# The second half of a feed-forward down product: twelve chunks tile by tile instead of eight, and the first tile's transposes moved into the second tile's products

## The chip, the cores and the metric

The kernel runs on one core of a Trainium2 chip. The time is that of the device for one execution, in microseconds (us). Its engines are named as in the profile: PE (TensorE, with PEld for its weight loads), DVE (VectorE), ACT (ScalarE), POOL (GpSimd) and SP (SyncE), which only issues transfers.

## The reference

A first block (neighbourhood attention beside a gated delta rule) is followed by two layers of a second block, on 256 tokens of 1024 features. The change touches the two feed-forward parts of each layer and the layer norm behind each:

```python
def swiglu(x, w_up, w_down):
    a, b = jnp.split(x @ w_up, 2, axis=-1)
    return (jax.nn.silu(a) * b) @ w_down
...
    for i in range(DEPTH_2):
        x = layer_norm(ALPHA * x + 0.5 * swiglu(x, ffn1_up[i], ffn1_down[i]), ln1_g[i], ln1_b[i])
        mix = token_mix(x, w_in[i], ...)
        x = layer_norm(ALPHA * x + mix, ln2_g[i], ln2_b[i])
        ple = jax.nn.sigmoid(x @ w_ple_gate[i]) * (p[i] @ w_ple[i])
        x = layer_norm(ALPHA * x + 0.5 * swiglu(x, ffn2_up[i], ffn2_down[i]) + ple, ln3_g[i], ln3_b[i])
```

The hidden width is 2816, so the down product sums over 22 chunks of 128.

## The kernel before

**Layout of the work.** The 256 tokens are two tiles (t = 0, 1) of 128 partitions. A float32 product is made of three products in a rounded format: the activations and the weights are each split into a high part and a low part (`hi`, `lo`), and `split_products` issues hi*hi, hi*lo and lo*hi for one chunk of 128 features and one tile. Each is one 128x512 matmul.

**Weights.** They come from HBM as one stream of slots of 1 MB (four chunks of 512 columns), in the order in which PE uses them, into a ring of four slots. SP issues the transfer of a slot as soon as PE has released the slot four places before it. For each slot ("piece" below) ACT copies the high part (`head(upto)`, two copies), then DVE subtracts it for the low part (`part(upto)`, two subtractions). The high part of a piece takes the buffer of the piece four places before it, so it too waits for that release. `head` and `part` are calls at fixed places of each engine's program. Every engine runs its own program in the order written; the engines meet at semaphores.

**The feed-forward.** `ffn(L, f)` on PE makes eleven column blocks of the up product, then the down product in two column halves of 22 chunks. Its eleven slots are numbered 0 to 10 here. The second half uses part of slot 5 and slots 6 to 10; slot 8 holds chunks 10 to 13, slot 9 chunks 14 to 17, slot 10 chunks 18 to 21. Chunks 0 to 13 are made for both tiles in turn, and the last eight for tile 0 and then for tile 1, so that the layer norm of tile 0 can be made while PE works on tile 1. A slot is normally released when the next is taken; slot 9 is held until tile 1 has used it, slot 10 until the end.

**The seam.** What stands between one feed-forward and the product behind it is called the seam here. There are three such seams: in layer 0 from the first feed-forward to the input projection, from layer 0's second feed-forward to layer 1's first up product, and in layer 1 from the first feed-forward to the input projection. The last feed-forward of the kernel has none: the output follows. At a seam each tile goes through: `residual` on DVE (add, statistics), `norm_root` on ACT (a square root), `layer_norm` on DVE, `tile_features` on PE (eight transposes into two banks), `features_hi` on ACT, `features_lo` on DVE. The next product is a `tile_gemm`: eight chunks for tile 0, then for tile 1, out of two pieces, called A (chunks 0 to 3) and B (chunks 4 to 7); after chunk 5 of tile 0 it issues tile 1's transposes (`between`). The piece behind B is called C. The order on the engines around a seam is:

- PE: tile 0's last eight chunks, tile 1's last eight, tile 0's transposes, `tile_gemm` chunks 0 to 5 of tile 0, tile 1's transposes, the rest.
- ACT: high parts of A and B, root of tile 0, `features_hi` of tile 0, root of tile 1, high part of C, `features_hi` of tile 1.
- DVE: low part of A, residual and norm of tile 0, low part of B, residual of tile 1, `features_lo` of tile 0, norm of tile 1, low part of C, `features_lo` of tile 1.

`norm_tiles`, which writes DVE's order, also serves the seam behind the token mixer (`which == 2`), where the order stays.

Of the kernel before, what the change touches and what calls it, by code (L numbers as in the profile page):

```python
# [10 lines left out]
LAYERS = 2  # L11
FF = 2816
FK = FF // P
FB = FF // 256
# [58 lines left out]
SPLIT_FFN = 3 * FB  # L73
# [6 lines left out]
def build(nc, stream, const, const_2, par1, par2, ln_params, rpb_bands, x_in, ctx_in, positions, out):  # L80
# [8 lines left out]
    with ctx:  # L89
# [292 lines left out]
        def _(pe):  # L382
# [77 lines left out]
            def split_chunks(width=512, hold=None):  # L460


                per = SLOT // width if width == 512 else KD
                held = []

                def chunk(k):
                    if len(held) <= k // per:
                        if held and (hold is None or len(held) < hold):
                            release(SPLIT_SLOTS[held[-1]])
                        held.append(state["split"])  # L470
                        assert SPLIT_SLOTS[state["split"]] == state["slot"]
                        state["slot"] += 1
                        state["split"] += 1
                        held_half[0] = 0
                    j = held[k // per]
                    at = slice(k % per * width, (k % per + 1) * width)
                    if held_half[0] <= (at.stop - 1) // (SLOT // 2):
                        held_half[0] = (at.stop - 1) // (SLOT // 2) + 1
                        sem, before = lo_sem(j)
                        pe.wait_ge(sem, before + held_half[0])  # L480
                    hi, lo = parts(j)
                    return hi[:, at], lo[:, at]
                held_half = [0]

                def done(name=None, i=-1):
                    release(SPLIT_SLOTS[held[i]], name)
                return chunk, done
# [22 lines left out]
            def split_products(o, sem, hi, lo, t, k, wh, wl, first, last):  # L510
                at = slice(t * P, (t + 1) * P)
                mm(o, hi[:, k, at], wh, first, False)
                mm(o, hi[:, k, at], wl, False, False)
                mm(o, lo[:, k, at], wh, False, last, sem if last else None)
# [28 lines left out]
            for blk in range(4):  # L543
                w, done = chunks(KD)
# [67 lines left out]
            for k in range(KD):  # L612
                at = slice(32 * k, 32 * k + 32)
# [377 lines left out]
            def tile_features(name, ready, t):  # L991
                for b in range(2):
                    pe.wait_ge(S(ready), t + 1)
                    o, sem = open_bank((name, t, b))
                    for i in range(4):
                        k = 4 * b + i
                        tr(o[:, i * P:(i + 1) * P], xtok[:, t, k * P:(k + 1) * P], sem if i == 3 else None)

            def ffn(L, f):
                def hidden(cb):  # L1000
                    for t in range(2):
                        moved(pe, ((f"up{L}{f}", cb), t))
                    o, sem = open_bank((f"hT{L}{f}", cb))
                    for j in range(2):
                        for t in range(2):
                            tr(o[:, (2 * j + t) * P:(2 * j + t + 1) * P], hh[:, cb % 2, t, j * P:(j + 1) * P],
                               sem if j and t else None)
                for cb in range(FB):
                    if f == 1 and cb == 0 and L:
                        tile_gemm((f"up{L}{f}", cb), xT_hi, xT_lo, f"xT{L}0", lambda: tile_features(f"xT{L}0", f"x{L}0", 1))  # L1010
                    else:
                        split_gemm((f"up{L}{f}", cb), xT_hi, xT_lo, [0, 1], KD,
                                   pairs=f"xT{L}0" if f == 1 and cb == 0 else None)
                    if cb:
                        hidden(cb - 1)
                w, done = source = split_chunks(hold=FB - 1)
                split_gemm((f"down{L}{f}", 0), hfT_hi, hfT_lo, [0, 1], FK, 512, source, 0, f"hT{L}{f}",
                           lambda: hidden(FB - 1))
                outs = [open_bank(((f"down{L}{f}", 1), t)) for t in range(2)]
                tail = FK - 8  # L1020
                for k in range(tail):
                    for t, (o, sem) in enumerate(outs):
                        split_products(o, sem, hfT_hi, hfT_lo, t, k, *w(FK + k), k == 0, False)
                for t, (o, sem) in enumerate(outs):
                    for k in range(tail, FK):
                        split_products(o, sem, hfT_hi, hfT_lo, t, k, *w(FK + k), False, k == FK - 1)
                        if t == 1 and k == FK - 5:
                            done(None, FB - 2)
                done(((f"down{L}{f}", 1), 1))

            for L in range(LAYERS):
                if L == 0:
                    to_features("xT00", lambda t, k: xtok[:, t, k * P:(k + 1) * P], "x00")
                else:
                    tile_features(f"xT{L}0", f"x{L}0", 0)
                ffn(L, 1)
                tile_features(f"xT{L}1", f"x{L}1", 0)
                tile_gemm((f"in{L}", 0), xT_hi, xT_lo, f"xT{L}1", lambda: tile_features(f"xT{L}1", f"x{L}1", 1))
                for b in range(1, 4):
                    split_gemm((f"in{L}", b), xT_hi, xT_lo, [0, 1], KD)  # L1040
# [141 lines left out]
                source[1](((f"pp{L}", 1), 1))  # L1182
                tile_gemm((f"pg{L}", 0), xT_hi, xT_lo, f"xT{L}2", lambda: tile_features(f"xT{L}2", f"x{L}2", 1))
                split_gemm((f"pg{L}", 1), xT_hi, xT_lo, [0, 1], KD)
                ffn(L, 2)
            assert state["slot"] == SLOTS_1 + LAYERS * SLOTS_L, state
            for t, s in enumerate(BIAS_SLOTS):
                slot_free[s] = S("nmx"), 8 * t + 8
# [118 lines left out]
        def _(act):  # L1307
# [40 lines left out]
            def head(upto):  # L1348

                while headed[0] < upto:  # L1350
                    j = headed[0]
                    slot = SPLIT_SLOTS[j]
                    loaded(act, slot)
                    if last_user(j) is not None:
                        freed(act, SPLIT_SLOTS[last_user(j)])
                    if j == 8:
                        act.wait_ge(S("conv_act"), 12)
                    if j == 9:
                        summed(act, ("dnt", 11))
                    for i in range(2):  # L1360
                        at = (slot % RING) * SLOT + i * SLOT // 2
                        copy(parts(j)[0][:, i * SLOT // 2:(i + 1) * SLOT // 2], ring[:, at:at + SLOT // 2])\
                            .then_inc(S("w_hi_done"), 1)
                    headed[0] += 1
# [224 lines left out]
            def ffn(L, f, j, after):  # L1589

                for cb in range(FB + 1):
                    if cb < FB:
                        head(j + 2 * cb + 4)
                        for t in range(2):
                            if cb >= 2:
                                moved(act, ((f"up{L}{f}", cb - 2), t))
                            ps, _ = take(act, ((f"up{L}{f}", cb), t))
                            A(hs[:, cb % 2, t, :], ps[:, 0:256], ACT.Silu).then_inc(S(f"silu{L}{f}"), 1)  # L1598
                    if cb:
                        ps, _ = take(act, (f"hT{L}{f}", cb - 1))  # L1600
                        copy(hfT_hi[:, 2 * cb - 2:2 * cb, :], by256(ps)).then_inc(S(f"hT_hi{L}{f}"), 1)
                head(after)

            def features_hi(L, which, t):
                for b in range(2):
                    ps, _ = take(act, (f"xT{L}{which}", t, b))
                    copy(xT_hi[:, 4 * b:4 * b + 4, t * P:(t + 1) * P], by128(ps)).then_inc(S(f"xT_hi{L}{which}"), 1)

            def norm_root(L, which, t):
                root(f"var{L}{which}", t + 1, rst[:, t, 0:1], mv2[:, t, 1:2], eps_ln)  # L1610

            for L in range(LAYERS):
# [8 lines left out]
                ffn(L, 1, j1, at + 2)  # L1621
                norm_root(L, 1, 0)
                features_hi(L, 1, 0)
                norm_root(L, 1, 1)
                head(at + 3)
                features_hi(L, 1, 1)
# [106 lines left out]
                norm_root(L, 3, 0)  # L1733
                if ahead:
                    features_hi(L + 1, 0, 0)
                norm_root(L, 3, 1)
                if ahead:
                    head(j2 + SPLIT_FFN + 3)
# [4 lines left out]
        def _(dve):  # L1743
# [481 lines left out]
            def norm_tiles(L, which, name, scale, nxt, ahead):  # L2225

                residual(L, which, name, 0, 1, scale)
                layer_norm(L, which, 0)
                if nxt:
                    part(ahead - 1)  # L2230
                residual(L, which, name, 1, 1, scale)
                if nxt:
                    features_lo(*nxt, 0)
                layer_norm(L, which, 1)
                if nxt:
                    part(ahead)
                    features_lo(*nxt, 1)
# [391 lines left out]
```

## Time and profile before

| | us |
|---|---|
| median of three runs | 1789.26 |
| lowest, highest | 1786.34, 1792.15 |
| the profiled execution, its own time | 1787.02 |
| its span in the trace | 1785.2 |
| PE busy in the span | 1697.8 (95%) |
| DVE busy | 1090.6 (61%) |
| ACT busy | 828.6 (46%) |

The profile counts a matmul as busy from its start to a modelled end, and matmuls overlap, so the pitch from start to start says more than a duration does. "Idle before <- releaser" is the time for which an engine stood still and what ended it. PEclk is the granted clock of TensorE, 1.00 for the higher of its two levels. Times in the trace are counted from the start of the span.

### The profile page before, as it was taken

How to read it: one execution, taken by the hardware profiler on the slowest of the kernel's cores; microseconds unless marked ns; L12 is line 12 of the kernel's file. 1: busy time of each engine (PE TensorE's matmuls, PEld its weight loads, DVE VectorE, ACT ScalarE, POOL GpSimd, SP SyncE). 2: the span in 40 equal slices, each digit the busy share in tenths (PEclk: the TensorE clock that was granted, in tenths of full speed). 3: DMA queues.
4: the chain of work that ended last, by engine and by line, in shares of the span. 5: the costliest groups of instructions: out<-in, count | busy, mean ns of one | idle time of the engine just before them, and what ended most of it. 6: DMA issues, size and time to landing. Idle time of an engine off the chain costs nothing.

```text
span 1785.2 us, 24091 instructions
## 1 busy us (share of the span) xinstructions
PE 1697.8 (95%) x9832; PEld 1373.6 (77%) x9832; DVE 1090.6 (61%) x1618; ACT 828.6 (46%) x1208; POOL 62.3 (3%) x48
## 2 busy tenths in 40 slices
PE   7999988779999999999989999999999999899998
PEld 2878877677468887887878888788887878788886
DVE  3579576977245546555776555655556557775555
ACT  3444565535034444553635444444435546354442
POOL 0000133110000000000000000000000000000000
PEclk9999998888999999999989999999999999999999
DMA  8333421010465555543435555565555434365553
GB/s 346 142 121 116 165 72 26 26 49 1 165 243 180 181 189 185 199 156 120 163 141 212 189 182 186 204 206 186 187 191 190 169 136 155 130 224 185 182 186 118
DMA packets 41517, 285.75 MB, mean 160 GB/s; under 512 B 4416, under 2 KB 6592, under 8 KB 8000
## 3 DMA queue, kind: packets, MB, share of 16 engines
q1 hardware_dynamic: 39120, 268.61, 42.8%
q0 software_dynamic: 2288, 15.60, 2.2%
q8 instruction: 79, 1.29, 0.3%
q14 instruction: 30, 0.25, 0.0%
HBM read 283.14 MB, written 1.05 MB: 159 GB/s over the span
## 4 chain that ended last, share of the span: by engine, by line
PE 84%; DVE 9%; ACT 3%; DMA 2%; issue 1%; SPq 0%; POOL 0%; DVEq 0%; ACTq 0%; POOLq 0%
PE psum L415 80%; PE psum L418 3%; DVE arena L1757 2%; DMA ring<-stream 2%; DVE ring_lo L1763 2%; DVE cst L1757 1%; DVE arena L1760 1%; DVE cst L1763 1%; ACT cst L1321 1%; DMA arena<-stream 1%; DVE cst L1988 1%; ACT arena L1321 0%; ACT w_hi L1321 0%; ACT L1587 0%; DVE arena L2222 0%
## 5 line engine op out<-in xcount | busy, mean ns | idle before, releaser
L1763 DVE TENSOR_TENSOR ring_lo<-ring,w_hi 128x1024 fp32r<-128x1024 f32 x416 | 489.0, 1221 | 241.6 <-ACT w_hi L1321 240.3
L1321 ACT ACTIVATE w_hi<-ring 128x1024 fp32r<-128x1024 f32 x416 | 415.6, 1053 | 322.2 <-DMA ring<-stream 250.5
L415 PE MATMUL psum<-w_hi,xT_hi 128*128 128x512 f32 (+1 forms) x1184 | 466.1, 394 | 12.9 <-DVE xT_lo L1763 12.2
L415 PE MATMUL psum<-w_hi,xT_lo 128*128 128x512 f32 (+1 forms) x1184 | 461.0, 389 | 0.0
L415 PE MATMUL psum<-ring_lo,xT_hi 128*128 128x512 f32 (+1 forms) x1184 | 460.5, 389 | 0.0
L415 PEld LDWEIGHTS psum<-w_hi,xT_hi 128*128 128x128 f32 x1184 | 224.5, 190 | 59.4 <-issue 14.8
L415 PEld LDWEIGHTS psum<-w_hi,xT_lo 128*128 128x128 f32 x1184 | 224.3, 189 | 46.6
L415 PEld LDWEIGHTS psum<-ring_lo,xT_hi 128*128 128x128 f32 x1184 | 224.7, 190 | 44.0
L1757 DVE TENSOR_TENSOR arena<-psum,arena 128x256 f32<-128x256 f32 (+1 forms) x144 | 73.8, 519 | 175.8 <-ACT arena L1598 124.6
L1321 ACT ACTIVATE arena<-psum 128x512 f32<-128x512 f32 (+6 forms) x165 | 87.0, 556 | 194.9 <-PE psum L415 139.5
L415 PE MATMUL psum<-arena 32*32 32x32 f32 (+7 forms) x2088 | 143.4, 257 | 33.9 <-ACT arena L1542 7.0
L415 PEld LDWEIGHTS psum<-arena 32*32 32x32 f32 (+3 forms) x2088 | 129.2, 160 | 48.6 <-issue 34.5
L415 PE MATMUL psum<-w_hi,hfT_hi 128*128 128x512 f32 x352 | 137.7, 391 | 0.0
L415 PE MATMUL psum<-w_hi,hfT_lo 128*128 128x512 f32 x352 | 137.1, 389 | 0.0
L415 PE MATMUL psum<-ring_lo,hfT_hi 128*128 128x512 f32 x352 | 137.0, 389 | 0.0
L418 PE MATMUL psum<-cst,arena 128*128 128x128 f32 (+1 forms) x676 | 97.6, 281 | 16.9 <-DVE arena L1760 13.9
L1598 ACT ACTIVATE arena<-psum 128x256 f32<-128x256 f32 x88 | 33.6, 384 | 166.9 <-PE psum L415 166.9
L418 PEld LDWEIGHTS psum<-cst,arena 128*128 128x128 f32 (+1 forms) x676 | 81.3, 144 | 36.0 <-DVE arena L1760 15.6
L1763 DVE TENSOR_TENSOR ring_lo<-ring,w_hi_first 128x1024 fp32r<-128x1024 f32 x50 | 65.1, 1347 | 22.6 <-ACT w_hi_first L1321 22.5
L415 PEld LDWEIGHTS psum<-w_hi,hfT_lo 128*128 128x128 f32 x352 | 66.1, 188 | 13.8
L415 PEld LDWEIGHTS psum<-ring_lo,hfT_hi 128*128 128x128 f32 x352 | 66.1, 188 | 13.6
L415 PEld LDWEIGHTS psum<-w_hi,hfT_hi 128*128 128x128 f32 x352 | 66.1, 188 | 13.4
(245 smaller groups left out, 1828.6 us busy)
## 6 DMA issues: line engine op xcount, KB each, us to landing
ring<-stream SPq DMA_DIRECT2D x249, 1024.0 KB, 4.8
arena<-ln_params POOLq DMA_DIRECT2D x6, 1024.0 KB, 6.2
arena<-par POOLq DMA_DIRECT2D x2, 1858.0 KB, 9.6
arena<-stream SPq DMA_DIRECT2D x3, 1024.0 KB, 7.0
arena<-x_in POOLq DMA_DIRECT2D x2, 1024.0 KB, 8.9
ring<-rpb_bands SPq DMA_DIRECT2D x4, 512.0 KB, 6.1
cst<-const POOLq DMA_DIRECT2D x1, 1728.0 KB, 7.9
arena<-ctx_in POOLq DMA_DIRECT2D x1, 1024.0 KB, 19.1
```

The source lines that it names most:

```text
L415: owe(nc.tensor.matmul(o, lhsT, rhs, start=first, stop=last), sem)
L418: owe(nc.tensor.transpose(o, i, ident), sem)
L1321: return A(o, i, ACT.Copy)
L1598: A(hs[:, cb % 2, t, :], ps[:, 0:256], ACT.Silu).then_inc(S(f"silu{L}{f}"), 1)
L1757: return V_.tensor_tensor(o, a, b, ALU.mult)
L1760: return V_.tensor_tensor(o, a, b, ALU.add)
L1763: return V_.tensor_tensor(o, a, b, ALU.subtract)
L1988: note(V_.stream_shuffle(o, diagonal, [x // 4 * 4 + c for x in range(32)]))
```

## The change

Four edits go together. On PE the part made tile by tile grows from 8 to 12 chunks, and three slots are held (slot 8 is released only when tile 1 has used it). Tile 0's transposes are issued before the last chunk of tile 1 instead of behind it. On ACT the high part of piece B moves from ahead of tile 0's root to behind tile 0's `features_hi`. On DVE (for the norms behind a feed-forward) `features_lo` of tile 0 moves ahead of tile 1's residual, and the low part of piece C ahead of tile 1's norm; the low part of B keeps its place ahead of both.

```diff
-            def ffn(L, f):
+            def ffn(L, f, following=None):
...
-                w, done = source = split_chunks(hold=FB - 1)
+                w, done = source = split_chunks(hold=FB - 2)
...
-                tail = FK - 8
+                tail = FK - 12
...
                 for t, (o, sem) in enumerate(outs):
                     for k in range(tail, FK):
                         split_products(o, sem, hfT_hi, hfT_lo, t, k, *w(FK + k), False, k == FK - 1)
+                        if t == 1 and k == FK - 9:
+                            done(None, FB - 3)
                         if t == 1 and k == FK - 5:
                             done(None, FB - 2)
+                        if t == 1 and k == FK - 2 and following:
+                            tile_features(*following, 0)
                 done(((f"down{L}{f}", 1), 1))
...
-                else:
-                    tile_features(f"xT{L}0", f"x{L}0", 0)
-                ffn(L, 1)
-                tile_features(f"xT{L}1", f"x{L}1", 0)
+                ffn(L, 1, (f"xT{L}1", f"x{L}1"))
...
-                ffn(L, 2)
+                ffn(L, 2, (f"xT{L + 1}0", f"x{L + 1}0") if L + 1 < LAYERS else None)
...
-                head(after)
+                head(after - (f == 1 or L + 1 < LAYERS))
...
                 features_hi(L, 1, 0)
+                head(at + 2)
                 norm_root(L, 1, 1)
                 head(at + 3)
                 features_hi(L, 1, 1)
...
                     features_hi(L + 1, 0, 0)
+                    head(j2 + SPLIT_FFN + 2)
                 norm_root(L, 3, 1)
...
                 layer_norm(L, which, 0)
                 if nxt:
                     part(ahead - 1)
+                if nxt and which != 2:
+                    features_lo(*nxt, 0)
                 residual(L, which, name, 1, 1, scale)
-                if nxt:
+                if nxt and which == 2:
                     features_lo(*nxt, 0)
+                elif nxt:
+                    part(ahead)
                 layer_norm(L, which, 1)
                 if nxt:
                     part(ahead)
```

In `norm_tiles`, `part(ahead - 1)` makes the low part of piece B and `part(ahead)` that of piece C. The second `part(ahead)` then finds nothing left to do where the first has run.

## Rows read from the trace of the kernel before

**Rows 1.** The page: the span of the profiled execution.

```profile
span 1785.2 us, 24091 instructions
```

**Rows 2.** What PE waited for, 500 to 1785 us: in all, times, longest.

```profile
PE psum L415 <- DVE xT_lo L1763: 12.2, 4, 3.4
```

**Rows 3.** The chain that ended last, 600 to 1785 us: start, duration, what.

```profile
645.74 43.80 PE psum L415 x193
...
689.56 4.79 DMA ring<-stream
...
711.21 68.33 PE psum L415 x334
```

**Rows 4.** PE in order of time at the first seam: start, duration, what.

```profile
700.02 1.03 PE L418 MATMUL psum<-cst,arena 128*128 128x128 f32 x8
...
704.37 0.47 PE L415 MATMUL psum<-w_hi,xT_hi 128*128 128x512 f32 x1 [3.31 <-DVE xT_lo L1763]
...
710.17 1.04 PE L418 MATMUL psum<-cst,arena 128*128 128x128 f32 x8
```

**Rows 5.** ACT in order of time at the first seam.

```profile
688.99 2.01 ACT L1321 ACTIVATE w_hi<-ring 128x1024 fp32r<-128x1024 f32 x2 [3.55 <-DMA ring<-stream]
...
700.66 1.08 ACT L1321 ACTIVATE xT_hi<-psum 128x512 fp32r<-128x512 f32 x2 [2.67 <-PE psum L418]
...
703.78 1.99 ACT L1321 ACTIVATE w_hi<-ring 128x1024 fp32r<-128x1024 f32 x2
```

**Rows 6.** DVE in order of time at the first seam.

```profile
684.52 2.36 DVE L1763 TENSOR_TENSOR ring_lo<-ring,w_hi 128x1024 fp32r<-128x1024 f32 x2 [3.14 <-ACT w_hi L1321]
690.09 2.36 DVE L1763 TENSOR_TENSOR ring_lo<-ring,w_hi 128x1024 fp32r<-128x1024 f32 x2 [3.21 <-ACT w_hi L1321]
694.78 0.69 DVE L2204 SCALAR_TENSOR_TENSOR arena<-psum,arena 128x512 f32<-128x512 f32 x1 [2.33 <-PE psum L415]
...
699.61 2.36 DVE L1763 TENSOR_TENSOR ring_lo<-ring,w_hi 128x1024 fp32r<-128x1024 f32 x2
701.89 0.68 DVE L2204 SCALAR_TENSOR_TENSOR arena<-psum,arena 128x512 f32<-128x512 f32 x1
...
703.34 0.21 DVE L2208 BATCH_NORM_AGGREGATE small<-small 128x2 f32<-128x12 f32 x1
703.46 1.24 DVE L1763 TENSOR_TENSOR xT_lo<-psum,xT_hi 128x512 fp32r<-128x512 f32 x2
704.62 1.28 DVE L2219 SCALAR_TENSOR_TENSOR arena<-arena,small 128x1024 f32<-128x1024 f32 x1
...
706.13 1.28 DVE L2222 SCALAR_TENSOR_TENSOR arena<-arena,small 128x1024 f32<-128x1024 f32 x1
```

**Rows 7.** The line that issues the stream's slots, 672 to 712 us.

```profile
DMA to landing us min/median/max: 4.7/4.8/5.0
```

**Rows 8.** PE at the second seam: the transposes of tiles 0 and 1.

```profile
1144.91 1.03 PE L418 MATMUL psum<-cst,arena 128*128 128x128 f32 x8
...
1155.20 1.04 PE L418 MATMUL psum<-cst,arena 128*128 128x128 f32 x8
```

**Rows 9.** PE at the third seam: the transposes of tiles 0 and 1.

```profile
1336.85 1.03 PE L418 MATMUL psum<-cst,arena 128*128 128x128 f32 x8
...
1346.76 1.04 PE L418 MATMUL psum<-cst,arena 128*128 128x128 f32 x8
```

**Rows 10.** A stretch of the first seam: PE busy (x), PEclk, DMA share, GB/s.

```profile
705.80:709.21 3.41, 3.41 (x9) 0.51 0.20 34
```

**Rows 11.** PE behind a shorter stop, ahead of layer 0's output product.

```profile
834.55 0.50 PE L415 MATMUL psum<-w_hi,yT_hi 128*128 128x512 f32 x1 [1.58 <-DVE yT_lo L1763]
```

**Rows 12.** That stretch: busy of PE, PEld, DVE, ACT, POOL, then PEclk, DMA.

```profile
829.00:838.00 9.00, 7.42 (x43) 6.22 (x42) 6.12 (x17) 5.38 (x10) 0.00 (x0) 1.00 0.42 151
```

**Rows 13.** DVE in order of time at the kernel's end.

```profile
1777.64 0.69 DVE L2204 SCALAR_TENSOR_TENSOR arena<-psum,arena 128x512 f32<-128x512 f32 x1 [0.94 <-PE psum L415]
```

## The prediction

> **What bounds the kernel now.** I read the chain that ended last first. Behind 600 us it is nearly all PE: 193 products in 43.80 us, a pitch of 0.227 us, and then 68 us of PE again behind the first seam [rows 3]. It leaves PE at the seams. PE's waits name the link: four stops, 12.2 us in all, for DVE's low part of the features [rows 2]; one is 3.31 us at the first seam [rows 4]. So a seam's time is the order in which DVE and ACT come to their work. I take the first seam (700 us) in the engines' orders of time.
>
> PE ends the down product and starts tile 0's transposes at 700.02, stops, restarts at 704.37, and starts tile 1's transposes at 710.17 [rows 4]. ACT makes tile 0's high features from 700.66, 0.64 behind the transposes' start [rows 5]. DVE could follow at once, but stands in the low part of B (699.61 to 701.97) and then in tile 1's residual; it reaches `features_lo` at 703.46, and PE restarts 0.91 later [rows 4, 6]. The restart costs more than the stop: 18 products take 5.80 us against 18 x 0.227 = 4.09, because for 3.41 us the granted clock is 0.51, the lower of TensorE's two levels, 1.2 GHz and not 2.4 [rows 4, 10]. One seam thus holds some 3.3 + 1.7 = 5 us that a better order could win. That is the prize; now whether this order wins it.
>
> **Twelve chunks tile by tile.** The number of products is the same, so by itself this costs nothing on PE. Tile 0 ends 12 products earlier (12 x 0.227 = 2.72 us). Tile 1 now takes 36 x 0.227 = 8.17 us, from 691.85. Tile 0's DVE work starts as soon as A's low part is done (690.09 + 2.36 = 692.45) instead of at 694.78 [rows 6]. From there to the end of B's start it took 699.61 - 694.78 = 4.83 us, so tile 0 is normed by 697.3. Slot 10 is wanted at 691.85 - 2.72 = 689.1; its low part is done at 684.52 + 2.36 = 686.9, so it keeps 2.2 us. If this cover is gone, each us late is a us on PE.
>
> **Three slots held.** B's slot and buffer come free only when tile 1 has used slot 8: 12 products behind 691.85, at 694.6, and its transfer is issued some 0.45 later, at 695.0 (before, 24 products ahead of 694.57, at 689.1, and issued at 689.56 [rows 3]). Landing takes 4.7 to 5.0 us [rows 7]: B lands at about 699.8 instead of 694.35. Nothing on SP's queue overtakes it, and the next transfer (slot 9's release) keeps its time.
>
> **Tile 0's transposes inside tile 1's products.** They start three products earlier, at 700.02 - 0.68 = 699.34, and tile 0 was normed 2 us before, so PE does not wait. The eight cost PE what they cost before. This moves tile 0's features 0.68 us forward, no more.
>
> **ACT's order.** High features of tile 0: 699.34 + 0.64 = 699.98, for 1.08, to 701.06 [rows 5]. Only then the high part of B, 701.04 to 703.05 (the transfer has landed by then).
>
> **DVE's order.** This is what decides. DVE is through with tile 0's norm at 697.3, and its next instruction is B's low part. That starts 1.10 behind ACT's copy (690.09 - 688.99, [rows 5, 6]), at 702.15, and ends at 704.5. DVE stands still for nearly 5 us, and behind it in its queue wait `features_lo` of tile 0, tile 1's residual and everything else. That DVE doesn't pass over such work is in the rows: tile 1's residual starts at 701.89, when B's low part ends, though PE had finished that tile by 700.3 [rows 4, 6]. The Trainium skill says the same of the rule itself ("PSUM — Partial Sum Buffer", section "Engine vs sequencer instructions": "ScalarE/VectorE/GpSimdE queues are strict FIFO"); if it didn't bind here, the sum would be the gain of rival 1, and by it the sum is the loss below; the trace agrees.
>
> So `features_lo` starts at 704.4 (was 703.46), and PE restarts at 705.3 (was 704.37), having issued the same work: +0.9. The stop on PE, from about 701 to 705.3, is 4.3 us instead of 3.3.
>
> The second stop is new. Two low feature parts (704.4 to 705.6), tile 1's residual from 705.55, its statistics 1.66 later (703.34 + 0.21 - 701.89) at 707.2. ACT's root of tile 1 waits for them, and C's high part stands behind that root: it starts 0.23 behind the statistics (703.78 against 703.55), at 707.45. C's low part, now ahead of tile 1's norm, starts 1.10 later, 708.55, and ends at 710.9. The norm of tile 1 takes 706.13 + 1.28 - 704.62 = 2.79: normed at 713.65. PE starts tile 1's transposes at about 713.7 instead of 710.17. From tile 0's transposes to tile 1's the new order needs 713.7 - 699.34 = 14.4 us, whatever the clock does in between: PE has its 18 products done by 705.3 + 5.8 + 0.2 = 711.3 even at the lower clock.
>
> **The sum.** First seam: 713.7 - 710.17 = +3.55. The same 14.4 at the other two: 1144.91 - 0.68 + 14.38 = 1158.6 against 1155.20, +3.4 [rows 8]; 1336.85 - 0.68 + 14.38 = 1350.55 against 1346.76, +3.8 [rows 9]. Together +10.8. Behind each seam the chain is PE alone for 68 us [rows 3], so the delay stays. At the kernel's end nothing is won: tile 1's residual starts on the last product, at 1777.64, with DVE already idle for 0.94 [rows 13], so an earlier tile 0 shortens nothing.
>
> One cost is unseen in the trace: what the clock does after the second stop. That stop is 713.7 - 711.3 = 2.4 us (2.4 to 2.9 over the seams). Behind 3.3 us of stop the clock fell and cost 1.7 [rows 4, 10]; behind 1.58 us it stayed at 1.00 [rows 11, 12]. The bounds are 0 and 1.7 a seam, 0 and 5.1 in all. The new stop lies between those two rows, about midway; of three seams I take one with a fall, 1.7. The loss after the first stop no longer counts, since it lies inside the wait for tile 1. A gain below zero is excluded here: the wait for tile 1 doesn't shorten by PE being faster.
>
> [...]
>
> Sum: 10.8 + 1.7 = +12.5 us against the profiled execution: 1787.02 + 12.5 = 1799.5. Its span is 1785.2 [rows 1], so 1.8 lies around it and isn't touched. The median of the runs is 2.24 above the profiled one, so on it I predict 1789.26 + 12.5 = 1801.8 us.
>
> **Rivals.** (1) *Faster: DVE isn't held by B.* If B's low part were no obstacle, `features_lo` could start at 699.34 + 0.64 + 0.54 + 0.1 = 700.6, PE restart at 701.5, and the clock stay up. Tile 1's residual would run from 701.9 and its norm end at about 706.3, so its transposes start at 706.4: -3.8 a seam, 1789.26 - 11.3 = 1778. For it: the tile-0 path really is 2 us ready, and the stop is really made by DVE's order. Against it: B would have to land by about 694.5 for its copies to be made in ACT's free time, and it lands at 699.8; and the copies stand behind `features_hi` anyhow. Chance 0.07. (2) *Slower by more: the clock falls after every second stop.* +10.8 + 5.1 = +15.9, 1805.2. Chance 0.20. (3) *The delay is taken up later*, where DVE and not PE is late, ahead of the mixer's last products, or a seam's second stop is shorter than I have it: three quarters of it would have to go, leaving some +3, 1792 (it decides from -7 of the 12.5 on, where less than 5.4 is left). Against it stands the chain, PE from 711 on [rows 3]. Chance 0.08. (4) *Slots 9 and 10 come too late* for the earlier tail: a slot's landing of 5.0 instead of 4.8 doesn't use up 2.2 us; a us or two a seam more, 1806. Chance 0.03.
>
> **How the numbers follow.** The forecast itself (+10.8 to +14) has 0.62. A measurement of this kernel tells 0.3%, 5.4 us, from no change. Rivals (2) and (4) and the forecast are slower: 0.85. (3) is the same: 0.08. (1) is faster: 0.07. The range leaves out (1) and (3), 0.15, and takes in both bounds of the clock with a run's spread of some 3 us to the low side and 2 to the high: 1789.26 + 10.8 - 4 = 1796 to 1789.26 + 15.9 + 2 = 1807.
>
> **What the changed profile would show.** Right: two stops of PE at each seam, one of some 4.3 us ended by DVE `xT_lo`, one of some 2.5 us ahead of the second group of eight transposes, ended by DVE's norm of tile 1; DVE idle for nearly 5 us until ACT's `w_hi`; 14.4 us from one group of transposes to the other. B's transfer issued 5.4 us later. Wrong: DVE in `features_lo` within 2 us of the transposes' start; or PE running from the down product into `tile_gemm` without a stop; or stops before the transposes of tile 0, which would mean that tile 0's norm is late.

## The result, and the profile after

The changed kernel takes 1800.23 us (median of 20 runs, 1795.13 to 1809.39), the kernel before 1790.29 (20 runs, 1781.39 to 1803.13). The ratio is 1.0056, with a 95% interval of 1.0037 to 1.0076: slower by some 10 us. I had said 1801.8 and +12.5.

PE's waits in the changed kernel, 500 to 1800 us (line, what it waited for, us in all, times, longest), against [rows 2]:

```profile
PE psum L415 <- DVE xT_lo L1768: 14.9, 4, 4.3
...
PE psum L418 <- DVE arena L2227: 5.6, 3, 2.4
```

The wait for the low features is longer by 2.7 us over the three seams, and there is a kind of wait that wasn't there before: three times, PE's transposes (L418) wait for the last instruction of a layer norm (L2227, which was L2222). The changed kernel's PE in order of time, at the first seam, against [rows 4]:

```profile
703.04 1.03 PE L418 MATMUL psum<-cst,arena 128*128 128x128 f32 x8
...
709.02 0.60 PE L415 MATMUL psum<-w_hi,xT_hi 128*128 128x512 f32 x1 [4.25 <-DVE xT_lo L1768]
...
717.37 1.09 PE L418 MATMUL psum<-cst,arena 128*128 128x128 f32 x8 [2.38 <-DVE arena L2227]
```

Two stops, of 4.25 and 2.38 us, and 717.37 - 703.04 = 14.33 us between the two groups of transposes, where it was 10.15. Its DVE in order of time at the same seam, against [rows 6]:

```profile
699.45 1.28 DVE L2227 SCALAR_TENSOR_TENSOR arena<-arena,small 128x1024 f32<-128x1024 f32 x1
705.80 2.36 DVE L1768 TENSOR_TENSOR ring_lo<-ring,w_hi 128x1024 fp32r<-128x1024 f32 x2 [5.07 <-ACT w_hi L1324]
708.08 1.28 DVE L1768 TENSOR_TENSOR xT_lo<-psum,xT_hi 128x512 fp32r<-128x512 f32 x2
709.28 0.68 DVE L2209 SCALAR_TENSOR_TENSOR arena<-psum,arena 128x512 f32<-128x512 f32 x1
...
712.24 2.36 DVE L1768 TENSOR_TENSOR ring_lo<-ring,w_hi 128x1024 fp32r<-128x1024 f32 x2 [1.31 <-ACT w_hi L1324]
714.52 1.28 DVE L2224 SCALAR_TENSOR_TENSOR arena<-arena,small 128x1024 f32<-128x1024 f32 x1
```

Tile 0 is normed at 700.73, 2.3 us before PE comes to its transposes. Then DVE stands still for 5.07 us for B's high part, with tile 0's low features behind it in its queue; and again before tile 1's norm for C's high part. Its ACT, against [rows 5]:

```profile
703.67 1.08 ACT L1324 ACTIVATE xT_hi<-psum 128x512 fp32r<-128x512 f32 x2 [5.53 <-PE psum L418]
704.64 2.00 ACT L1324 ACTIVATE w_hi<-ring 128x1024 fp32r<-128x1024 f32 x2
710.97 0.30 ACT L1590 ACTIVATE small<-small 128x1 f32<-128x1 f32 x1 [4.32 <-DVE small L2213]
711.17 1.99 ACT L1324 ACTIVATE w_hi<-ring 128x1024 fp32r<-128x1024 f32 x2
```

ACT had idled for 5.53 us before it copied tile 0's high features, and it copied B right behind them, with no wait for the transfer. The granted clock in the 18 products between the two stops, and behind tile 1's transposes (PE busy, PEld, DVE, ACT, POOL, then PEclk), against [rows 10]:

```profile
709.02:714.80 5.78, 5.78 (x18) 4.42 (x18) 4.40 (x7) 2.19 (x3) 0.00 (x0) 0.70 0.00 0
717.37:727.00 9.63, 9.63 (x47) 8.08 (x48) 5.95 (x10) 5.99 (x8) 0.53 (x1) 1.00 0.68 221
```

The clock fell behind the first stop, as before the change, and not behind the second. It was the same at the other two seams: two stops each (4.34 and 1.36 us, 4.25 and 1.82 us), and no fall behind the second.

**A measure for the seams.** Two executions of one kernel differ by more than the change itself makes (the runs of before span 22 us). So I measure each seam inside its own trace: from the first product of the down product's uninterrupted part (645.50 in the first seam of before) to the start of the 40th product behind tile 1's transposes (719.91). It takes in both stops and what the clock does behind them. Before: 74.41, 74.56 and 74.21 us, 223.18 in all. Changed: 78.00, 78.03 and 78.01, 234.04 in all. The seams cost 10.9 us more, and the runs say 9.9. A figure of the seams comes from one execution, the profiled one.

The two profiled spans differ by 14.1 us (1799.3 and 1785.2). The other 3.2 is three pieces: +3.7 ahead of the first seam, -3.2 between the first and the second, +2.8 behind the third. No edit stands in the first two. Behind the third stands the last feed-forward with its twelve chunks, but the last 240 products of its down product take 54.5 us in both traces, so the 2.8 lies ahead of them. I take all three for the scatter of one execution, and the ten traces of this study bear that out: the first stretch takes 640.1 to 658.6 us in them, the second 366.0 to 370.6, the third 428.7 to 432.9, with no order by kernel.

### The profile page after: what moved, and what is told of

It is laid out like the page before. It is cut to its first block, busy times and chain, and to the rows that moved or that the text cites. A ratio compares the mean times of both kernels' runs of the same rounds, so it can differ in the third digit from the quotient of the medians.

```text
span 1799.3 us, 24088 instructions
## 1 busy us (share of the span) xinstructions
PE 1705.1 (95%) x9832; PEld 1378.9 (77%) x9832; DVE 1091.0 (61%) x1618; ACT 828.8 (46%) x1208; POOL 61.8 (3%) x48
## 4 chain that ended last, share of the span: by engine, by line
PE 84%; DVE 9%; ACT 3%; issue 2%; DMA 1%; SPq 0%; POOL 0%; DVEq 0%; ACTq 0%; POOLq 0%
PE psum L415 81%; PE psum L418 3%; DVE ring_lo L1768 2%; DVE arena L1762 1%; DVE cst L1762 1%; DMA ring<-stream 1%; DVE arena L1765 1%; ACT arena L1324 1%; ACT cst L1324 1%; DMA arena<-stream 1%; ACT w_hi L1324 0%; DVE cst L1768 0%; DVE cst L1993 0%; DVE arena L2227 0%; DVE arena L2224 0%
## 5 line engine op out<-in xcount | busy, mean ns | idle before, releaser
L418 PE MATMUL psum<-cst,arena 128*128 128x128 f32 (+1 forms) x676 | 98.0, 282 | 21.4 <-DVE arena L1765 13.9
L418 PEld LDWEIGHTS psum<-cst,arena 128*128 128x128 f32 (+1 forms) x676 | 81.6, 145 | 41.4 <-DVE arena L1765 15.6
```

The costliest lines, as they stand in the source:

```text
L418: owe(nc.tensor.transpose(o, i, ident), sem)
```

## The experiments

Each kernel was timed against the kernel before on the same chip. "Seams" is the measure above, less the 223.18 us of before; "runs" is the difference of the medians; the interval is that of the ratio.

| kernel | seams, us | runs, us | ratio and 95% interval |
|---|---|---|---|
| changed | +10.9 | +9.9 | 1.0056 (1.0037 to 1.0076) |
| C's low part behind tile 1's norm | +4.9 | +1.2 | 0.9999 (0.9973 to 1.0024) |
| B's low part behind tile 0's features | +13.9 | +9.2 | 1.0054 (1.0030 to 1.0078) |
| eight chunks, two slots | +11.2 | +12.4 | 1.0063 (1.0029 to 1.0097) |
| twelve chunks, three slots alone | +19.2 | +14.6 | 1.0071 (1.0041 to 1.0101) |
| before, with one swap on DVE | -4.7 | -4.2 | 0.9975 (0.9957 to 0.9992) |
| both behind, transposes early | -2.3 | +1.1 | 0.9998 (0.9969 to 1.0028) |
| the same, tile 1's one chunk later | +0.3 | +0.7 | 1.0009 (0.9987 to 1.0032) |
| transposes early alone | +7.4 | +14.8 | 1.0085 (1.0055 to 1.0116) |

The two columns don't agree everywhere. In three rows the seams' figure lies outside the interval of the runs: +4.9 against -4.8 to +4.3 (experiment 1), +19.2 against +7.3 to +18.1 (experiment 4), +7.4 against +9.8 to +20.7 (experiment 8). The seams show what an order does to PE where it acts; what it does to the kernel's time is told by the runs.

**1. C's low part back behind tile 1's norm** (the changed kernel less one of its edits):

```diff
-                elif nxt:
-                    part(ahead)
                 layer_norm(L, which, 1)
```

> The changed kernel, with the low part of piece C moved back behind tile 1's norm. Everything else as changed. My theory (DVE's order makes both stops): the first stop stays at 4.3 us a seam; tile 1 is normed some 10.8 us behind tile 0's transposes, sooner than PE has its 18 products done (about 11.7 at the lower clock), so the second stop goes. Transposes to transposes 11.7 us instead of 14.3: -2.6 a seam, -8 us on the changed kernel, some +3 on the kernel before. Rival (the second stop comes from B's late transfer or the held slots): it stays at 14.3, no gain.

The second stop is gone at all three seams. PE's waits, 600 to 1800 us, have no L2227 any more, and the first stop is untouched:

```profile
PE psum L415 <- DVE xT_lo L1768: 12.9, 3, 4.3
```

DVE goes straight from tile 1's statistics into its norm, and C follows:

```profile
710.32 0.21 DVE L2213 BATCH_NORM_AGGREGATE small<-small 128x2 f32<-128x12 f32 x1
710.57 1.28 DVE L2224 SCALAR_TENSOR_TENSOR arena<-arena,small 128x1024 f32<-128x1024 f32 x1
...
712.08 1.28 DVE L2227 SCALAR_TENSOR_TENSOR arena<-arena,small 128x1024 f32<-128x1024 f32 x1
713.40 2.36 DVE L1768 TENSOR_TENSOR ring_lo<-ring,w_hi 128x1024 fp32r<-128x1024 f32 x2
```

From transposes to transposes it takes 11.5, 12.6 and 13.0 us instead of 14.3. My theory holds for the place of the second stop; the gain is 5.9 us on the seams and not 8, since now PE sets the end of this stretch, and behind a stop of 4.3 us its 18 products took 5.5, 6.5 and 7.0 us, more of them at the lower clock than I had reckoned with. The runs' +1.2 is not told from no change. The rival (the held slots or B's late transfer make the second stop) is out: both are in this kernel.

**2. B's low part behind tile 0's low features** (the changed kernel, C as changed):

```diff
-                if nxt:
-                    part(ahead - 1)
                 if nxt and which != 2:
                     features_lo(*nxt, 0)
+                if nxt:
+                    part(ahead - 1)
```

> The changed kernel, with the low part of piece B moved behind the low features of tile 0; C's still ahead of tile 1's norm. My theory: the first stop shrinks from 4.3 to under 1 us (features start 1.3 us behind the transposes and PE restarts 2.2 behind them), yet tile 1's chain on DVE only shortens from 14.3 to some 13.2 us, so the second stop grows from 2.4 to some 6.5 us: -1.1 a seam, about +7 us on the kernel before, and up to +12 if the clock falls behind each of the longer stops. Rival (the first stop is what costs, the second is small change): closing it gives 3 us or more a seam, about the time of the kernel before or less.

PE's waits, 600 to 1800 us:

```profile
PE psum L418 <- DVE arena L2227: 19.2, 3, 6.4
...
PE psum L415 <- DVE xT_lo L1768: 1.7, 3, 0.6
```

The first stop is down from 4.3 to 0.6 us, and the second up from 2.4 to 6.4: 13.07 us from transposes to transposes at each seam, against 13.2 expected. So the first stop was B's place on DVE; and closing it alone wins nothing, as the second is where tile 1's chain ends. Behind a stop of 6.4 us the clock fell at each of the three (granted 0.70, 0.74 and 0.83 over the next 10 us), and the seams came out at +13.9, 3 us worse than the changed kernel. The runs (+9.2, interval +5.4 to +14.0) hold both figures, so they don't show these 3 us.

**3. Eight chunks tile by tile and two held slots, everything else as changed:**

```diff
-                w, done = source = split_chunks(hold=FB - 2)
+                w, done = source = split_chunks(hold=FB - 1)
...
-                tail = FK - 12
+                tail = FK - 8
...
-                        if t == 1 and k == FK - 9:
-                            done(None, FB - 3)
```

> The changed kernel with eight chunks tile by tile and two held slots, as before the change; transposes inside tile 1's products and the orders of ACT and DVE as changed. Piece B's transfer is then issued 5.4 us earlier. My theory: nothing depends on that transfer, since B's high part is copied behind tile 0's high features; tile 0 is normed just at the transposes' place (0.1 to 0.3 us late), the 14.3 us from transposes to transposes stay: the time of the changed kernel, +0 to +1 us. Rival (the held slot and the late transfer make the loss): about the time of the kernel before, or less.

Both stops stay (PE's waits, 600 to 1800 us; L2225 is the norm here):

```profile
PE psum L415 <- DVE xT_lo L1766: 12.7, 3, 4.3
...
PE psum L418 <- DVE arena L2225: 5.2, 3, 2.4
```

From transposes to transposes it takes 14.39 us, and the seams are 0.4 us longer than the changed kernel's. B's early transfer was worth nothing, nor were the 2.7 us by which twelve chunks bring tile 0 forward. Neither makes the loss: the rival is out.

**4. Twelve chunks and three slots alone**, in the kernel before (its transposes, ACT and DVE untouched):

```diff
-                w, done = source = split_chunks(hold=FB - 1)
+                w, done = source = split_chunks(hold=FB - 2)
...
-                tail = FK - 8
+                tail = FK - 12
...
+                        if t == 1 and k == FK - 9:
+                            done(None, FB - 3)
```

> The kernel before with the twelve chunks tile by tile and the three held slots alone; transposes and the orders of ACT and DVE as before the change. My theory: the held slot lands B at 699.8 instead of 694.4, and ACT, which copies B ahead of tile 0's root, gives that root some 5 us later. Tile 0 is normed at about 704.9 instead of 699.6, and PE stops ahead of tile 0's transposes for nearly 5 us and again behind them: +3.6 to +5.3 a seam, +13 us in all. Rival (the held slots are harmless, as they only bring tile 0 forward): within 3 us of the kernel before.

ACT, in order of time at its first seam:

```profile
703.83 2.00 ACT L1323 ACTIVATE w_hi<-ring 128x1024 fp32r<-128x1024 f32 x2 [8.77 <-DMA ring<-stream]
705.85 1.28 ACT L1589 ACT_TABLE_LOAD   x1
707.15 0.29 ACT L1589 ACTIVATE small<-small 128x1 f32<-128x1 f32 x1
```

ACT waits 8.77 us for B's transfer, and tile 0's root stands behind it. PE stops for 4.8 to 4.9 us ahead of tile 0's transposes and for 2.8 behind them. The held slot does cost, in this order of ACT: +19.2 on the seams and +14.6 by the runs (I had said 13). I had the stops right and the clock wrong: the 18 products behind the second stop took 7.1, 6.6 and 6.5 us, and I had allowed 4.1 to 5.8. This also shows what the change's ACT edit is for: it takes B's transfer off tile 0's path, at the price of B's copy coming late. No run takes the ACT edit back alone, so its own share of the loss isn't measured.

**5. The kernel before with one swap on DVE**, and nothing of the change but that:

```diff
+                if nxt and which != 2:
+                    features_lo(*nxt, 0)
                 residual(L, which, name, 1, 1, scale)
-                if nxt:
+                if nxt and which == 2:
                     features_lo(*nxt, 0)
```

> The kernel before with one edit: on DVE, behind a feed-forward, the low features of tile 0 stand ahead of tile 1's residual. Theory (DVE's order sets each seam): low features at 701.9 instead of 703.5, PE restarts at 702.8 instead of 704.4, tile 1 is normed at the same place or 0.2 later (707.6), PE's stop shrinks from 3.3 to 1.7 us and the clock stays up behind it as it did behind 1.58 us elsewhere; tile 1's transposes at 707.7 instead of 710.2. -2.5 a seam, -7.6 us in all; -4.7 if the clock falls all the same. Rival (the clock's loss or PE itself sets the seam): less than 2 us in all.

DVE in order of time at the first seam:

```profile
699.26 2.36 DVE L1763 TENSOR_TENSOR ring_lo<-ring,w_hi 128x1024 fp32r<-128x1024 f32 x2
701.54 1.28 DVE L1763 TENSOR_TENSOR xT_lo<-psum,xT_hi 128x512 fp32r<-128x512 f32 x2
702.74 0.68 DVE L2204 SCALAR_TENSOR_TENSOR arena<-psum,arena 128x512 f32<-128x512 f32 x1
...
705.95 1.29 DVE L2222 SCALAR_TENSOR_TENSOR arena<-arena,small 128x1024 f32<-128x1024 f32 x1
```

Three of the four stops of [rows 2] are those of the seams (3.31, 3.45 and 3.31 us). In their place are now these, 600 to 1800 us:

```profile
PE psum L415 <- DVE xT_lo L1763: 6.4, 5, 2.0
...
PE psum L418 <- DVE arena L2222: 0.9, 2, 0.5
```

At the old place PE stops for 1.65, 1.96 and 1.77 us. Behind the first and the third the clock stayed up, and behind the second (1.96 us) it fell (PE busy, PEclk, DMA, one row a seam):

```profile
702.48:717.00 14.52, 13.57 (x62) 1.00 0.48 178
1141.80:1157.00 15.20, 15.20 (x64) 0.89 0.67 264
1332.07:1347.00 14.93, 13.95 (x63) 1.00 0.46 176
```

The seams are 4.7 us shorter, and the runs 4.2 (1782.69 us against 1786.89). That is the figure I had given for a fall at every seam, and there was one in three, so the -2.5 a seam of the expectation failed. At the first and the third seam, where the clock stayed up, tile 1's transposes did come 2.6 and 2.3 us earlier. But PE, now ahead of DVE, stopped twice more: 0.45 us for tile 1's norm, and 0.5 us behind the transposes for tile 1's low features, which stand behind C's low part. These two seams won 1.8 and 1.5 us, and the one with the fall won 1.5 too. So here, too, DVE's order sets the seam, and the fall cost next to nothing. This is the fastest kernel of the study, and the only one whose interval lies below 1.

**6. Both low parts behind, and tile 0's transposes two chunks earlier** (the edits of 1 and 2 on the changed kernel, and one more):

```diff
-                        if t == 1 and k == FK - 2 and following:
+                        if t == 1 and k == FK - 4 and following:
```

> The changed kernel with three edits: tile 0's transposes two chunks earlier inside tile 1's products, the low part of B behind tile 0's low features, the low part of C behind tile 1's norm. Theory: tile 0's features are complete at 700.5, before PE is through with the down product, so the first stop vanishes; PE then waits for tile 1's norm, about 707.8 on the clock of the first seam before, in one stop of some 2.7 us. Against the kernel before -2.4 a seam, -7 us in all, against the changed one -18; if the clock falls behind the stop, 1.7 a seam less. Rival (B's low part is then late for chunk 4, and PE stops there): no more than -3 us against the kernel before.

The first stop is gone: PE runs from the down product into the next. One stop is left, as long as expected (PE's waits, 600 to 1800 us):

```profile
PE psum L418 <- DVE arena L2227: 7.6, 3, 2.6
```

Yet the seams are only 2.3 us shorter than before, and the runs show nothing. Up to tile 1's transposes each seam had won 2.3 to 2.6 us; then the clock, at 1.00 ahead of the stop, fell behind it (PE busy, PEclk, DMA: ahead of the stop, then behind it at each seam):

```profile
714.00:718.20 4.20, 4.20 (x19) 1.00 0.90 320
...
720.84:730.00 9.16, 9.16 (x38) 0.81 0.46 141
1165.05:1174.00 8.95, 8.95 (x37) 0.81 0.83 319
1356.03:1365.00 8.97, 8.97 (x37) 0.81 0.40 129
```

Three of three. The 40 products behind tile 1's transposes take 10.3 to 10.6 us where the changed kernel takes 9.0. With a fall behind each stop the expectation had -2, and that is what came. (The profiled execution was the slowest of the twelve; it lost 13 us ahead of the first seam.)

**7. The same with tile 1's transposes one chunk later**, to break that stop in two:

```diff
-                        if between and t == 0 and k == 6:
+                        if between and t == 0 and k == at_k:
```

with `at_k` 7 at the three seams and 6 elsewhere.

> The kernel with three edits (transposes of tile 0 two chunks earlier, B's low part behind tile 0's low features, C's behind tile 1's norm) and one more: at the seams tile 1's transposes stand behind chunk 6 of the next product instead of chunk 5. The three edits alone shortened the seams by 2.3 us each up to tile 1's transposes, but left a stop of 2.5 us ahead of them, and each of the three stops was followed by a fall of the clock. Theory (the clock's fall behind that stop gave the gain back): three products move ahead of the stop, 0.7 us; it splits into one of 1.8 and one of some 0.7 us behind the transposes, the products end at the same place, the clock stays up behind all or most of them, and the seams come out 1.7 us shorter each: -7 us against the kernel before instead of the -2 of the three edits. Rival (the fall doesn't hang on this stop's length): the clock falls as before, -2 us.

This theory fell. The stops came out as meant, 1.86, 1.96 and 1.94 us ahead of the transposes and 0.95, 1.20 and 0.21 behind them, and the clock fell at the first and the third all the same, at the first for longer than at any seam of experiment 6 (13 of the 40 products at the lower pace, where it was 9, 7 and 7):

```profile
709.86:722.00 12.14, 11.19 (x41) 0.72 0.44 150
1151.86:1162.00 10.14, 8.94 (x42) 1.00 0.86 330
1342.15:1352.00 9.85, 9.63 (x39) 0.83 0.52 171
```

+0.3 on the seams (I had said -7), 2.6 worse than 6. That the stop's own length decides is not borne out.

**8. Tile 0's transposes two chunks earlier, alone** (the third edit of 6 on the changed kernel).

> The changed kernel with tile 0's transposes two chunks (1.36 us) earlier and nothing else. Theory: the whole chain from transposes to transposes (14.3 us) moves forward by at most 1.36 us, and by less if piece B, landing at about 699.8 on the first seam's clock, is now what ACT waits for: -1.0 to -1.3 us a seam against the changed kernel, +7 against the kernel before. Rival (tile 0's transposes weren't on the path): no difference from the changed kernel.

The seams are 3.5 us shorter than the changed kernel's (expected: 3 to 3.9), so tile 0's transposes were on the path; from transposes to transposes it takes 14.5 to 14.6 us. The first stop is 3.1 us, the second 2.4. The runs, only four of them, stand at +14.8 (interval +10 to +21) and don't follow the seams' +7.4. Where the rest would come from stays open: the profiled execution of this kernel is 13.2 us longer than that of before, 7.4 of it at the seams and the rest in the stretches between them, which scatter by as much in the other traces.

## Why the prediction was right

**DVE's order.** "This is what decides" held, by experiments 1 and 2: each of the two low parts, moved, takes its own stop away (the first down to 0.6 us). The tail and the held slots (experiment 3) and the place of the transposes (experiment 8) leave both. ACT's order, which makes B's high part late, wasn't changed back by itself. I had 14.38 us from transposes to transposes, and they measured 14.33, 14.34 and 14.34. The first stop was put at 4.3 and is 4.25 to 4.34; the restart at +6.0 behind the transposes is +5.98, +6.08 and +5.98. B's transfer was issued 5.5 us later inside the seam, where I had 5.4.

**Twelve chunks, three slots, transposes moved.** Put at nothing in the changed kernel. Experiment 3 bears it out for the first two (0.4 us on three seams). The transposes came 0.66 us earlier inside the seam, where I had 0.68. The cover I named for slot 10 (2.2 us) held: PE has no stop ahead of tile 0's transposes. What I didn't say is that the held slot is harmless because ACT's order changed with it; with ACT's old order it costs 19 us on the seams (experiment 4).

**The sum of the seams.** +3.55, +3.4 and +3.8 against the measured 3.59, 3.47 and 3.80; 10.8 against 10.9.

**The term that was mis-sized.** The clock behind the second stop: I had taken one fall in three, 1.7 us, between 0 and 5.1. In the profiled execution it measured 0 of 3, so the term is nothing. My sum, 12.5, is 2.6 us above the runs' 9.9; 1.7 of that is this term. The runs alone couldn't have told it: their interval (6.6 to 13.6 us) holds the sum with it and without it. I had also reckoned the second stop at 2.4 to 2.9 us; it is 2.38, 1.36 and 1.82, since the clock was low for more of the 18 products at the last two seams. They took 5.8, 6.7 and 6.4 us, so the 5.8 that I called their time "even at the lower clock" was one fall's and no bound. As said there, this changed nothing: the wait is for tile 1's norm. But the price of a fall was reckoned for a stop of 2.4 to 2.9 us, and two of the three were shorter, near the 1.58 us behind which the clock had stayed up. That none fell is better luck than the sum allowed for, and no run here shows why.

**The kernel's end.** No gain, as forecast: from the last product run's end to the end of the span it is 7.7 us in both, and DVE idles for 3.65 us ahead of tile 1's residual instead of the 0.94 of [rows 13]. The 2.7 us that tile 0 won turned into idle time:

```profile
1791.75 0.69 DVE L2209 SCALAR_TENSOR_TENSOR arena<-psum,arena 128x512 f32<-128x512 f32 x1 [3.65 <-PE psum L415]
```

**The rivals.** Rival 1 (DVE isn't held by B) is refuted by the 5.07 us in DVE's row. Rival 2 (a fall behind every second stop) didn't happen in this kernel, though the clock did fall at all three seams behind the stop ahead of tile 1's transposes in experiments 2 and 6. Rival 3 (the delay is taken up later) is refuted by the runs: it left less than 5.4 us, and their interval begins at 6.6. Rival 4 (late slots) didn't occur.

## What to carry to other kernels

When an instruction of a chain is moved forward, look at what still stands ahead of it in the same queue and what that waits for: here the low features moved ahead of a residual that was ready, and stayed behind a weight piece that was not. The one swap that passes ready work (experiment 5) won 4.2 us; the whole set around it lost 9.9. And where two tiles leapfrog, a stop closed for the first comes back at the second unless its own chain gets shorter too.

## What the runs showed of the hardware

PEclk, the granted clock, tells what a stop of PE costs behind it. With the clock up before it, it fell behind each of the 18 stops of 3.05 to 6.4 us (three seams each of before, the changed kernel and experiments 1, 2, 3 and 8), and behind the three of 2.5 to 2.6 us in experiment 6. Below 2 us it isn't the length that tells. In experiment 5 it fell behind 1.96 us and stayed up behind 1.65 and 1.77. In experiment 7 it stayed up behind 1.96 us and another 1.20 us soon after (granted 1.00 over 10 us), and at the next seam it fell behind 1.94.

Second stops were another matter. In the changed kernel and in experiments 3 and 8 they were of 1.25 to 2.4 us and were never followed by a fall (nine seams); there the clock had been low for part of the 18 products ahead of each. In experiment 4 it stayed low right behind a second stop of 2.8 us (granted 0.56, 0.61 and 0.61 over the 18 products).

A fall made the products behind it 0.8 to 3.0 us longer, without any order by the length of the stop: 1.5 to 1.7 us behind 3.3 us (before), 1.4 to 2.9 behind 4.3 (experiment 1), 0.8 to 2.1 behind 6.4 (experiment 2). With three seams that can be as much as a reordering wins. It is paid only where PE, and not DVE, is late behind the stop: in the changed kernel the extra time lay inside the wait for tile 1's norm, and in experiment 5 the two seams without a fall had short waits for DVE instead. Why experiment 7's broken stop didn't help stays open.

The Trainium skill ("TensorE: Matmul & The Clock Gate", section "HAM oscillation — how this bites in real kernels") tells of a kernel in which PE waits some 3 to 5 us for each piece of its weights and starts at the lower clock after every wait. The 18 falls above, behind 3.05 to 6.4 us, agree with that. The falls behind 2.5 us (experiment 6) and behind 1.96 us (experiment 5) come at shorter stops than it tells of.
